# Column groups for the first modulation, a later context, and the delta preparation moved into the attention's steps

### What is the reference?

```python
m = silu(cvec) @ w_mod + b_mod              # six vectors, for the tokens and for the context
h, hc = modulate(x, norm1_g, sh1, sc1), modulate(ctx, norm1_g, cmod[0], cmod[1])
# modulate(x, g, shift, scale) = rms_norm(x, g) * (1 + scale) + shift
q_a, k_a, v_a, qkv_d, z_d, a_f, a_b, b_f, b_b = split(h @ w_in)     # and the same of hc
o_attn = rms_norm(block_attention(q_a, [k_ctx, k_a], [v_ctx, v_a]), attn_out_g)
q, k, v = silu(depthwise_conv(qkv_d))                # q and k then l2-normed per head
g = -exp(a_log) * softplus(a + dt_bias); beta = sigmoid(b)
o_gdn = chunk_gated_delta(q, k, v, g, beta, state)   # forward and backward, gated by silu(z_d)
x = x + g1 * (concat(o_attn, o_gdn) @ w_out)
# then a conv FFN, and a second model: two layers (attention + retention), a dense FFN and a
# mixture of 8 experts
```

### What was edited?

It does the following:

- The first modulation's matmuls (units 0 to 7) run with a left operand of 32 columns in four column groups (partitions 0, 32, 64, 96), ScalarE copies the 128 rows, and TensorE sums them with the constant `pick` one unit behind.
- The tokens' squares are summed by ScalarE from the rows as they land (`accum_out`), not by TensorE; the copies of the turned tokens go from ScalarE to VectorE.
- The context lands behind unit 0 of w_in, and is turned after the first two q projections. The later vectors, the gate weights (now in two copies) and `con2` go from ScalarE's queue into SyncE's, ahead of units 3 and 4 of w_in.
- The gate projection runs in column groups right after v; the rest of the gates' work is in steps 0 to 3, the silus of q and k in step 8, the l2 norms in steps 8 to 14, the turns of the keys in the last four stages.
- Silus of v and z, the turns of the values and the norm of the attention's output go behind levels 1 to 3 of the delta rule.

```diff
-    allc[:, 640] = i % 32 == 0
+    allc[:, 640:656] = (row % 32) == np.arange(16)[None, :]
...
-        cs = sb("cs", [P, 8, 2])
+        cs = sb("cs", [P, 8, 32])
...
         DELTA = [("prepare", 0), ("fill", 0), ("extract", 0)]
         for lv in range(1, 6):
             DELTA += [("level", 0, lv), ("fill", lv)]
+            if lv < 4:
+                DELTA += [(("values", "norm_sum", "norm_spread")[lv - 1], 2)]
...
                 for k in range(KT):
-                    ins = mm(bank[0:2, 0:UW], cs[:, k, 0:2], w[:, k, :], start=k == 0, stop=k == KT - 1)
+                    g = 32 * (k % 4)
+                    ins = mm(bank[g:g + 32, 0:UW], cs[:, k, :], w[:, k, :], start=k < 4, stop=k >= 4)
...
+            def ada_sum(u, bank):
+
+                A.moved(pe, ("ada", 0, u))
+                for j in range(2 * u, 2 * u + 2):
+                    ins = mm(bank[:, 2 * j:2 * j + 2], arows[:, j * P:(j + 1) * P], c_all("pick", 2), start=True, stop=True)
+                    if j == 2 * u:
+                        pay(ins)
+                return ins
 
...
             turn_vectors("vec0", (0,))
-            norm_sum(0)
-            norm_sum(1)
+            pe.wait_ge(x_landed, 16)
+            turn_tokens(0)
             pe.wait_ge(cs_ready, 1)
+            adat = B.take(pe, "adat")
             for u in range(8):
                 ada_rows(u)
-            pe.wait_ge(v_landed, 16 * V_LOADS)
-            turn_vectors("vec", (1, 2, 3))
-            A.moved(pe, ("ada", 0, 7))
...
-            norm_spread(0)
-            norm_spread(1)
+                if u:
+                    ada_sum(u - 1, adat)
+                if u == 2:
+                    norm_spread(0)
+            B.done("adat", ada_sum(7, adat))
...
+                if u == 0:
+                    pe.wait_ge(ctx_landed, 16)
+                    turn_tokens(1)
+                    norm_spread(1)
...
+            pe.wait_ge(wab_landed, 32)
+            bank = A.take(pe, "abr")
+            for k in range(KT):
+                g = 32 * (k % 4)
+                ins = mm(bank[g:g + 32, :], wab[:, k, :], hT[:, k, :], start=k < 4, stop=k >= 4)
+                if k == 0:
+                    pay(ins)
+            A.done("abr", ins)
+
+            def gate_sums():
+
+                A.moved(pe, "abr")
+                bank = A.take(pe, "ab", readers=2)
+                for tt in range(4):
+                    ins = mm(bank[:, tt * 16:(tt + 1) * 16], abrow[:, tt * P:(tt + 1) * P], c_all("pick", 16), start=True, stop=True)
+                    if tt == 0:
+                        pay(ins)
+                A.done("ab", ins)
+
...
+                    gate_sums()
...
+                    gate_totals()
                 else:
+                    if 12 <= i < 15:
+                        l2_spread(2 * (i - 12))
+                        l2_spread(2 * (i - 12) + 1)
                     stage(i - 3)
+                    if i == 9:
+                        l2_sum(0)
+                        l2_sum(1)
+                    elif i == 10:
+                        l2_sum(2)
             for i in range(2 * HQ - 3, 2 * HQ + 3):
                 stage(i)
-            pe.wait_ge(wab_landed, 16)
-            bank = A.take(pe, "ab", readers=2)
-            for tt in range(4):
-                for k in range(KT):
-                    ins = mm(bank[:, tt * 16:(tt + 1) * 16], hT[:, k, tt * P:(tt + 1) * P], wab[:, k, :],
-                             start=k == 0, stop=k == KT - 1)
-                    if tt == 0 and k == 0:
-                        pay(ins)
-            A.done("ab", ins)
-            for h in range(4):
-                pe.wait_ge(d_ready, 1 + h)
-                bank = A.take(pe, ("vtm", h))
-                for tt in range(4):
-                    ins = nc.tensor.transpose(bank[:, tt * P:(tt + 1) * P], ybuf[:, h, tt * P:(tt + 1) * P], ident)
-                A.done(("vtm", h), ins)
-
-            for which, at_, nh, nt in (("q", 0, 4, 2), ("k", 8, 4, 4)):
-                bank = A.take(pe, ("l2", which))
-                for h in range(nh):
-                    pe.wait_ge(sqd_ready, 1 if which == "q" else 2 + h // 2)
-                    for tt in range(nt):
-                        c = h * T + tt * P if which == "q" else (1024 + h * 512 + tt * P) % 2048
-                        ins = mm(bank[:, h * nt + tt:h * nt + tt + 1], sq[:, c:c + P], ones[:, 0:1], start=True, stop=True)
-                A.done(("l2", which), ins)
-            for j in range(6):
-                pe.wait_ge(l2r_ready, 1 if j < 2 else 2)
-                bank = A.lend(pe, ("lb", j), l2_ready, 2 * (j + 1) if j < 2 else j + 3)
-                for c in range(4):
-                    ins = mm(bank[:, c * P:(c + 1) * P], l2r[:, 4 * j + c:4 * j + c + 1].to_broadcast([P, P]), ident,
-                             start=True, stop=True)
-                A.done(("lb", j), ins)
...
-            norm_sum(2)
...
-            norm_spread(2)
...
+                if i < 2 * HQ + 1:
+                    turn_keys(i - 13)
...
+            def values(n):
+
+                for h in range(4):
+                    pe.wait_ge(d_ready, 9 + h)
+                    bank = A.take(pe, ("vtm", h))
+                    for tt in range(4):
+                        ins = nc.tensor.transpose(bank[:, tt * P:(tt + 1) * P], ybuf[:, h, tt * P:(tt + 1) * P], ident)
+                    A.done(("vtm", h), ins)
+
...
+            def token_norm(s):
+
+                act.wait_ge((x_landed, ctx_landed)[s], 16)
+                for tt in range(TT):
+                    F(sq[:, tt * D:(tt + 1) * D], xraw[:, 2 * s + tt, :], ACT.Square, accum_out=rr[:, s, tt:tt + 1]).then_inc(sq_ready, 4)
+                act.wait_ge(sq_ready, 8 * s + 8)
+                F(rr[:, s, :], rr[:, s, :], ACT.Sqrt, bias=EPS, scale=1.0 / D).then_inc(root_ready, 1)
...
+            twice = cs[:, :, :].rearrange("p k (a b) -> p b k a", b=2)
+            for i, at_ in enumerate((V_C, V_CCTX)):
+                ins = F(twice[:, i, :, :], v(0, at_, 8).rearrange("p (k a) -> p k a", a=1).to_broadcast([P, 8, 16]), ACT.Silu)
+            ins.then_inc(cs_ready, 1)
+            token_norm(0)
             for u in range(8):
                 n = ("ada", 0, u)
-                A.free(n, F(sq[0:2, u * UW:(u + 1) * UW], A.full(act, n)[0:2, 0:UW], ACT.Copy))
-            A.moved(act, "vec")
-            F(cs2[:, :], v(1, V_C2, 8), ACT.Silu).then_inc(cs_ready, 1)
+                A.free(n, F(arows[:, u * UW:(u + 1) * UW], A.full(act, n)[:, 0:UW], ACT.Copy))
             shift(0)
+            token_norm(1)
+            for i in range(2):
+                ins = F(qA[:, i, :], A.full(act, ("q", i))[:, 0:T], ACT.Copy)
+                A.free(("q", i), ins)
             shift(1)
 
 
-            for i in range(4):
+            for i in range(2, 4):
...
+                if i == 8:
+                    silus(range(8))
+                    A.moved(act, "vec")
+                    F(cs2[:, :], v(1, V_C2, 8), ACT.Silu).then_inc(cs_ready, 1)
+                    act.wait_ge(d_ready, 8)
+                    F(sq[:, 0:1024], qF[:, :, :].rearrange("p a b -> p (a b)"), ACT.Square).then_inc(sqd_ready, 1)
+                    F(sq[:, 1024:2048], kF[:, 0:2, :].rearrange("p a b -> p (a b)"), ACT.Square).then_inc(sqd_ready, 1)
+                elif i == 10:
+                    A.full(act, ("l2", 0))
+                    F(sq[:, 0:1024], kF[:, 2:4, :].rearrange("p a b -> p (a b)"), ACT.Square).then_inc(sqd_ready, 1)
+                elif i == 11:
+                    act.wait_ge(l2sum_ready, 3)
+                    F(l2r[:, 0:8], l2r[:, 0:8], ACT.Sqrt, bias=EPS * P, scale=float(P))
+                    F(l2r[:, 8:24], l2r[:, 8:24], ACT.Sqrt, bias=EPS, scale=1.0).then_inc(l2root_ready, 1)
...
+                silus(range(8, 12))
+                for i in range(4):
+                    A.moved(act, ("z", i))
+                    step(F(zs[:, i, :], zs[:, i, :], ACT.Silu))
+                for h in range(4):
+                    n = ("vtm", h)
+                    A.free(n, F(v_tm[:, :, h, :], A.full(act, n)[:, :].rearrange("p (a b) -> p a b", a=4), ACT.Copy))
...
             norm(0)
+            turned_tokens(1)
+            norm_root(1)
             norm(1)
...
+                if name == ("in1", 1):
+                    sp.dma_start(xraw[:, 2:4, :], t["ctx"][0].rearrange("(a p) n -> p a n", p=P)).then_inc(ctx_landed, 16)
+                elif name == ("in1", 3):
+                    later_vectors()
+                elif name == ("in1", 4):
+                    sp.dma_start(con2[:, 0:C_ONE_W], t["constants"][:, C_ALL_W:C_ALL_W + C_ONE_W]).then_inc(con1_landed, 16)
```

More of the change, by code:

```diff
@@ L690, in proj, with turn_tokens @@
                 A.done(name, ins)
-            pe.wait_ge(con_landed, 16)
-            pe.wait_ge(x_landed, 32)
-            for s in range(2):
+            def turn_tokens(s):
                 for tt in range(TT):
@@ L787, in _, with gate_totals, l2_sum, l2_spread @@
             owe()
```

(213 more changed lines are left out.)

119 lines of the change are left out of this document (20 added, 99 removed).

### What did one profiled run look like?

One profiled execution on the slowest core, in us unless ns is written; L12 is line 12 of the kernel. 1 busy time (PEld: TensorE's weight loads), 2 busy tenths in 40 slices (PEclk: granted clock), 3 DMA queues, 4 the chain that ended last, 5 costly groups with the idle time before them and its releaser, 6 DMA issues.

```text
span 2241.2 us, 34097 instructions
## 1 busy us (share of the span) xinstructions
PE 2097.8 (94%) x13940; PEld 1776.8 (79%) x13940; DVE 1336.2 (60%) x2052; ACT 1060.3 (47%) x1543; POOL 47.2 (2%) x73
## 2 busy tenths in 40 slices
PE   7899788899999899899999987999999999999998
PEld 4645777889999786899988776888887878778887
DVE  0432156435555113488851225989897989888896
ACT  2222423225444222344321224868686867677774
POOL 0000022110000000000000000000000000000000
PEclk8999799999999899899989987999999999999998
DMA  9321012239788432278873022999898989898993
GB/s 301 126 76 56 19 63 73 96 113 308 252 270 263 134 130 93 76 247 292 292 242 131 0 104 73 366 315 366 297 376 281 377 300 367 301 352 315 332 347 113
DMA packets 313739, 483.80 MB, mean 216 GB/s; under 512 B 14461, under 2 KB 202318, under 8 KB 313294
## 3 DMA queue, kind: packets, MB, share of 16 engines
q1 hardware_dynamic: 309920, 478.53, 61.9%
q10 hardware_dynamic: 3630, 2.67, 0.4%
HBM read 480.10 MB, written 1.05 MB: 215 GB/s over the span
## 4 chain that ended last, share of the span: by engine, by line
PE 89%; DVE 6%; ACT 3%; issue 1%; DMA 0%; SPq 0%; DVEq 0%; ACTq 0%
PE bank L686 15%; PE bank L1307 11%; PE bank L1309 11%; PE bank L1308 11%; PE bank L1078 4%; PE bank L1081 4%; PE bank L1085 4%; PE bank L1199 3%; PE bank L665 2%; PE bank L1102 2%; PE bank L626 2%; PE bank L1105 2%; PE bank L1106 2%; PE bank L950 2%; PE bank L734 1%
## 5 line engine op out<-in xcount | busy, mean ns | idle before, releaser
L2514 DVE TENSOR_TENSOR ring_parts<-ring,ring_parts 128x1024 fp32r<-128x1024 f32 x480 | 583.3, 1224 | 92.0 <-ACT ring_parts L1896 54.9
L1896 ACT ACTIVATE ring_parts<-ring 128x1024 fp32r<-128x1024 f32 x480 | 509.0, 1062 | 183.2 <-PE bank L1309 182.8
L686 PE MATMUL bank<-arena,ring 128*128 128x256 f32 (+1 forms) x1360 | 342.5, 410 | 7.0 <-ACT arena L1565 3.3
L686 PEld LDWEIGHTS bank<-arena,ring 128*128 128x128 f32 x1360 | 260.1, 194 | 78.3 <-issue 42.7
L1307 PE MATMUL bank<-ring_parts,xg_parts 128*128 128x512 f32 (+1 forms) x768 | 295.9, 385 | 27.3 <-DVE ring_parts L2514 11.6
L1309 PE MATMUL bank<-ring_parts,xg_parts 128*128 128x512 f32 (+1 forms) x768 | 289.2, 377 | 0.0
L1308 PE MATMUL bank<-ring_parts,xg_parts 128*128 128x512 f32 (+1 forms) x768 | 289.1, 376 | 0.0
L1081 PE MATMUL bank<-act_parts,ring_parts 128*128 128x256 f32 x704 | 201.2, 286 | 0.0
L1307 PEld LDWEIGHTS bank<-ring_parts,xg_parts 128*128 128x128 f32 x768 | 146.7, 191 | 55.1 <-issue 25.7
L1309 PEld LDWEIGHTS bank<-ring_parts,xg_parts 128*128 128x128 f32 x768 | 146.7, 191 | 26.4
L1308 PEld LDWEIGHTS bank<-ring_parts,xg_parts 128*128 128x128 f32 x768 | 146.9, 191 | 25.0
(11 more groups left out here) (350 smaller groups left out, 3437.0 us busy)
## 6 DMA issues: line engine op xcount, KB each, us to landing
ring<-in_moe_w_up_dram SPq DMA_DIRECT2D x176, 512.0 KB, 5.8
ring<-in_moe_w_gate_dram SPq DMA_DIRECT2D x152, 512.0 KB, 5.6
ring<-in_moe_w_down_dram SPq DMA_DIRECT2D x152, 512.0 KB, 5.7
ring<-in_ada_w_dram SPq DMA_DIRECT2D x48, 1024.0 KB, 5.5
ring<-in_w_in_dram SPq DMA_DIRECT2D x39, 1024.0 KB, 5.7
ring<-in_w_mod_dram SPq DMA_DIRECT2D x24, 1024.0 KB, 5.3
ring<-in_w_up_dram SPq DMA_DIRECT2D x22, 1024.0 KB, 5.3
ring<-in_w_out_dram SPq DMA_DIRECT2D x12, 1024.0 KB, 5.1
```

The source lines that it names most:

```text
L686: ins = mm(bank[:, 0:width], w[:, k, j * P:(j + 1) * P], h[:, k, 0:width], start=k == 0, stop=k == KT - 1)
L1896: F(wH[n % AHEAD], raw[n % HALVES], ACT.Copy).then_inc(wh_ready, 1)
L2514: V.tensor_tensor(wL[n % AHEAD], raw[n % HALVES], wH[n % AHEAD], ALU.subtract).then_inc(wl_ready, 1)
```

### How fast was the old version?

| what | before |
| --- | --- |
| median of 3 runs, us | 2245.68 (2245.54 to 2252.14) |
| the profiled execution, us | 2243.01, span 2241.2 |
| TensorE matmul busy | 2097.8 us, 94% of the span |
| VectorE / ScalarE busy | 1336.2 us (60%) / 1060.3 us (47%) |
| DMA | 483.80 MB, mean 216 GB/s |

### What was predicted before the run?

TensorE was taken to bound the first modulation, then the attention's steps and later stages, with a gap of waits and low clock before the delta rule. 15 + 27 = 42 us off 2245.7 gave 2203 us, range 2186 to 2220.

### Did it help?

Faster: a run takes 1.7% less time than it did.

The kernel after takes 2208.75 us (median of four runs, 2205.56 to 2216.01); the kernel before took 2245.61 us in the same comparison. The ratio is 0.9833 with a 95% interval of 0.9803 to 0.9863, that is 36.9 us less. The profiled execution took 2208.13 us, its span is 2206.3 us.

A forecast was written before the change was run, and what follows sets the result against it.

The forecast's parts named there:

- The modulation would end with its landings at about 31 us: First modulation: column groups leave only the landing of about 9.8 MB; projections start at about 37 us, 26 us earlier.
- About 15 us of it would remain: Front of the kernel: of the 26 us earlier start of the projections, about 15 us remain after the costs behind it.
- The context's turn and wait: In the projections: the context's turn with its wait now stands there and costs about 5 us.
- the gate projection: In the projections: the gate projection now stands there and costs 2 to 3 us.
- the low clock: First projections: units waiting for DMA leave TensorE thinly busy, so they run partly at low clock, for 3 to 4 us.
- Between the attention and the delta rule 54.8 us would lie: From attention's end (236.16 us) to delta rule's start (290.92 us): gaps and low clock, 54.8 - 17 = 38 us, go.
- 17 us of TensorE's work: TensorE's work between attention and delta rule, 17 us at the full clock, moves into TensorE-bound steps and is paid there.
- 11 us would be given back: One attention step and the delta levels: ScalarE's silus and squares, waits for values and norm cost 11 us; net 27 us.
- The sum.: Whole kernel: 15 + 27 = 42 us less, later stages shifting with it, from 2245.7 to 2203 us.

### Why was the prediction right, and which step was mis-sized?

The main cause of the 36.9 us is that the delta rule no longer waits for its preparation. In the kernel before TensorE stood half idle and then at a clock of 0.61 between the attention's end (236.16 us) and the delta rule's first matmul (284.71 us). With the preparation alone put back behind the attention the kernel took 2233.2 us instead of 2208.75, so this part is worth 24.5 us. The rest, 12.4 us, is the earlier start: step 3 of the attention begins 15.6 us sooner than before.

- **The modulation would end with its landings at about 31 us, and the projections start at 37 us.** They end at 33.85 us and the projections start at 39.4 us: right, 2 us late. That the column groups are what frees the stage is only part of it. Taken out of the kernel after they cost 8.6 us (2217.36 us). Put alone into the kernel before they changed nothing (2247.36 beside 2246.68 us). There ScalarE started transfers from 31.4 to 43.6 us while all four banks waited for its copies; the kernel was still 5.3 us ahead at level 1 of the delta rule, and 3.6 of them were lost by the fifth fill in stops whose cause is open. With those starts behind the copies the groups gave 5.2 us (2240.52 beside 2245.75 us). The change takes away this obstacle too, and the context and the norm sums that held the modulation until 30.65 us, where it now begins at 12.78 us.
- **About 15 us of it would remain at the attention.** 15.6 us did at step 3, partly by luck: the start was 2 us worse than forecast (23.8 us earlier, not 26), and the costs behind it were smaller. The context's turn and wait took 4.1 us where 5 were forecast, the gate projection 1.9 us (2 to 3), and the low clock 1.7 us (3 to 4): the first two projections took 8.88 us in the kernel after and 7.14 us where the modulation ran without groups. The modulation's own last matmuls ran at the low clock too. The Trainium skill, page "TensorE: Matmul & The Clock Gate", section "HAM oscillation — how this bites in real kernels", describes a kernel whose TensorE falls back to the low clock at each wait for DMA, as its matmuls between two waits are shorter than the wait. This trace agrees in the main: the clock was 0.50 at 20 to 40 us with groups and waits, and 1.00 in the same stretch with the same transfers and 3.57 us of matmuls per unit. But the waits here (1.07 and 1.40 us) were no longer than the matmuls between them (1.07 us of a unit, then another 0.6 us of its sum), and the clock fell all the same.
- **Between the attention and the delta rule 54.8 us would lie, 17 us of TensorE's work in them being paid in the steps.** This is the mis-sized term. The end of the 54.8 us was taken from a row that is already in the delta rule; its first matmul is at 284.71 us, so the gap was 48.6 us. The steps from 3 on grew by 15.8 us (132.9 against 117.1 us with the preparation put back). That this is near 17 is in part chance. The 17 us counted only the stretches from 240 to 280 us, and held the turns of the values, which went into the levels. And of the 15.8 us about 3.2 are a low clock that the moved work brought with it: 32 one-column matmuls took 4.86 us where two times 16 at the full clock take 3.9, and the projection behind them 9.33 instead of 7.11 us. That stretch, 160 to 190 us, has a clock of 0.89 in all three kernels with the sums of the l2 norms in the steps, and of 1.00 with the preparation put back.
- **11 us would be given back in an attention step and in the levels.** The trace shows 10.5 us (52.9 against 42.4 us from level 1 to the fifth fill), again partly by luck. Against the kernel with the preparation put back (46.4 us) it is 6.5 us, and that much is the values and the norm; the other 4 us are stops of TensorE that differ between profiles of the same program. TensorE's wait for ScalarE's silus is part of the 6.5: with the silus moved away the levels took 3.5 us less, while the median (2.3 us less) stays within its scatter. No attention step was held by ScalarE: from step 3 to the attention's end TensorE is busy for all of the 132.9 us.
- **The sum.** 42 us were forecast: 15 and 27. The traces have 15.6 at step 3, 48.8 at level 1 and 38.3 at the fifth fill, then 34.9 at the end. The median is 36.9 us less, so the forecast was 5 us too good, about what the gap was overestimated by. The last 3.4 us go between the fifth fill and the end, nearly all ahead of the FFN. From the fifth fill to the FFN's norm sum the program is the same in all kernels, and it took 159.9 us before, 162.5 in both kernels with the groups put into the one before, 163.7 in the kernel after, and 165.6 to 167.2 in the three kernels made from it (preparation put back, silus moved, no groups). All that have the change are longer there than all that have not; why is open, since no edit touches this part of the program.

### What carries over to other kernels?

A preparation that needs several engines in turn costs TensorE's part of it in a stage that TensorE bounds, and its whole chain, at the low clock, in a place of its own: here a gap of 48 us went for 15.8 us in the steps and 6.5 us in the levels. Measure such a gap from the last matmul of one stage to the first of the next, in TensorE's timeline. The chain of the work that ended last leaves out what nothing waited for: its first row of the delta rule stands 6.2 us behind the first matmul, and its first of level 1 1.8 us. A faster matmul shows in full only once whatever frees its banks keeps up; look at the queue of the engine that copies them, transfer starts included.

### What did the runs show of the hardware that was not expected?

- **Column groups and the clock.** Eight matmuls of 256 columns with a left operand of 32 took 3.57 us without groups and 1.07 us in four groups at the full clock, 3.3 times less, but 1.94 us at the low clock, into which the waits between them let TensorE fall. The Trainium skill, page "TensorEngine Tiling (Array Packing)", section "Theoretical Speedup", states up to 4 times for a small dimension of 32. The trace agrees, with 3.3 times here.
- **Narrow matmuls and the clock.** TensorE's clock fell to 0.50 in the attention's steps while the profile shows no idle time, behind 32 matmuls of one column (4.86 us); 16 of them one step later (1.95 us) left it at 1.00. Work that is moved into a busy stage can slow that stage beyond its own length. Whether wider or spread out sums would avoid it was not tried.
- **Starts of transfers hold an engine.** The starts of 21 transfers kept ScalarE for 12 us. Twenty took 0.3 to 0.6 us each, and the one of the router's weights, in short pieces, 3.33 us (1.79 us in the kernel before).
- **The same stage is not equally long.** From level 1 to the fifth fill the program is the same in four of the kernels, and it took 42.4 us (before), 46.0 us (groups alone), 45.8 us (groups, later transfers) and 46.4 us (preparation put back). Stretches in which TensorE waits for nothing that the profile shows lie in it. The longest with the groups alone, and the one at the same place with the later transfers:

```profile
327.34 4.44 PE L951 MATMUL bank<-arena 64*64 64x64 f32 x91 [2.48 <-issue]
...
321.37 4.44 PE L951 MATMUL bank<-arena 64*64 64x64 f32 x91 [1.93 <-issue]
```

In these two kernels the stops stand before the same matmuls of each level, so they are not random; in the kernel before they stand elsewhere and are shorter (1.46 us at most). What sets them is open. A difference of up to 4 us between two kernels can be theirs, whatever the edit.
